# The mixers of a token tile in eleven steps instead of eight, with forgetting sums in PSUM of their own

### What does this kernel compute?

```python
def trunk_layer(x, ...):
    h = rmsnorm(x, g_attn)
    gq, gk, gv, gg, ga, fq, fk, fv, ff, mq, gates = split_cols(h @ w_in)
    log_a = log_sigmoid(ga @ gla_w_a2 + gla_b_a) / GLA_TAU
    o_gla, s_new = gla_recurrence(gq, gk, gv, log_a, gla_s0)     # blocks of 64 tokens
    o_gla = rmsnorm(o_gla, gla_g_out) * silu(gg)
    fq, fk = rmsnorm(fq, fox_g_q), rmsnorm(fk, fox_g_k)
    logf = log_sigmoid(ff + fox_b_f)
    c_all = cumsum(logf_all, axis=1)                             # the forgetting sums
    o_fox = fox_attention(fq, k_all, v_all, c_all[:, -T:], c_all)
    o_mem = mem_attention(rmsnorm(mq, mem_g_q), mem_k, mem_v)    # 256 memory tokens
    proj = einsum(stack([o_gla, o_fox, o_mem]), w_branch)
    x = x + einsum(sigmoid(gates), proj) @ w_out
    return x + peer_ffn(rmsnorm(x, g_ffn), peer_w_q, peer_sub_keys, peer_u, peer_v)

def one_block(xb):      # of peer_ffn: 128 tokens; top-16 of 8 heads chosen as idx, g
    u = take(u_tab, idx); a = gelu(einsum('thkd,td->thk', u, xb))
    return einsum('thk,thkd->td', g * a, take(v_tab, idx))
```

### What was edited?

The steps of `mix` ahead of the forgetting attention become 0 to 10 instead of 0 to 7, and the two behind it 11 and 12; the weight of a step stays 3. The work is spread anew over the steps. The forgetting sums are written to PB columns 512 to 527 instead of PC columns 0 to 15, so that the memory scores, which take all of PC, can be computed ahead of them. The means of squares are taken with a scale in the Square, so that one Sqrt serves 20 columns; the squares of the GLA output are summed by ScalarE itself, in four instructions with an accumulator, where ScalarE made one Square and VectorE one reduction.

```diff
 def mixer_steps(t):
-    steps = [("mix", t, k) for k in range(8)]
+    steps = [("mix", t, k) for k in range(11)]
...
-    return steps + [("mix", t, 8), ("mix", t, 9)]
+    return steps + [("mix", t, 11), ("mix", t, 12)]
...
-            if k == 2:
+            if k == 4:
...
+            if k == 6:
+                sp.wait_ge(s_trq, t + 1)
...
-        def forget_sums(T):
-            mm_(PC[:T, 0:FH], c.upto[:T, :T], ls[:T, 256:264], start=True, stop=True)
-            return mm_(PC[:, FH:2 * FH], c.ones[:T, :], ls[:T, 256:264], start=True, stop=True)
+        def forget_sums(ps, T):
...
-            if k == 3:
+            if k == 4:
...
-                pe.wait_ge(s_ls, t + 1)
-                forget_sums(T)
-                mm_(PA[:T, 0:256], c.upto16[:T, :T], ls[:T, 0:256], start=True, stop=True)
-                mm_(PA[:T, 256:512], c.after16[:T, :T], ls[:T, 0:256], start=True, stop=True)
-                for h in range(GH):
-                    ins = mm_(PA[:GDK, 512 + 2 * h:514 + 2 * h], ls[:T, h * GDK:(h + 1) * GDK], c.chunk16[:T, :],
-                              start=True, stop=True)
-                ins.then_inc(s_cum, 1)
-            if k == 4:
-                pe.wait_ge(s_aug, t + 1)
-                pe.wait_ge(s_eb, t + 1)
-                for h in range(FH):
-                    ins = tr_(PA[:AD, h * 128:h * 128 + T], q_aug[:T, h, :], c.ident[:T, :T])
-                ins.then_inc(s_trq, 1)
...
+            if k == 5:
...
-                keys_transposed(T).then_inc(s_trk, 1)
+                pe.wait_ge(s_z, t + 1)
...
-            if k == 5:
-                pe.wait_ge(s_qd, t + 1)
-                pe.wait_ge(s_qT, t + 1)
-                for h in range(2 * GH):
-                    ins = tr_(PA[:GDK, h * 128:h * 128 + T], qkd[:T, h, :], c.ident[:T, :T])
-                ins.then_inc(s_trg, 1)
+                pe.wait_ge(s_ls, t + 1)
+                forget_sums(PB[:, 512:528], T)
+                mm_(PA[:T, 0:256], c.upto16[:T, :T], ls[:T, 0:256], start=True, stop=True)
+                mm_(PA[:T, 256:512], c.after16[:T, :T], ls[:T, 0:256], start=True, stop=True)
+                for h in range(GH):
+                    ins = mm_(PA[:GDK, 512 + 2 * h:514 + 2 * h], ls[:T, h * GDK:(h + 1) * GDK], c.chunk16[:T, :],
+                              start=True, stop=True)
+                ins.then_inc(s_cum, 1)
+            if k == 6:
+                pe.wait_ge(s_aug, t + 1)
+                keys_transposed(T).then_inc(s_trk, 1)
+                pe.wait_ge(s_eb, t + 1)
+                for h in range(FH):
+                    ins = tr_(PA[:AD, h * 128:h * 128 + T], q_aug[:T, h, :], c.ident[:T, :T])
+                ins.then_inc(s_trq, 1)
+            if k == 7:
...
-            if k == 6:
+                pe.wait_ge(s_qd, t + 1)
+                pe.wait_ge(s_qT, t + 1)
+                for h in range(2 * GH):
+                    ins = tr_(PA[:GDK, h * 128:h * 128 + T], qkd[:T, h, :], c.ident[:T, :T])
+                ins.then_inc(s_trg, 1)
+            if k == 8:
...
-            if k == 7:
+            if k == 9:
...
             if k == 1:
...
-                a_(sq[:T, :], P[:T, CFQ:CFQ + 2 * BW], ACT.Square).then_inc(s_msqs, 1)
-                a_(sqm[:T, :], P[:T, CMQ:CMQ + BW], ACT.Square).then_inc(s_msqs, 1)
+                a_(sq[:T, :], P[:T, CFQ:CFQ + 2 * BW], ACT.Square, scale=FD ** -0.5).then_inc(s_msqs, 1)
+                a_(sqm[:T, :], P[:T, CMQ:CMQ + BW], ACT.Square, scale=MD ** -0.5).then_inc(s_msqs, 1)
...
+            if k == 2:
...
-                a_(st[:T, 20:36], st[:T, 0:16], ACT.Sqrt, bias=c.eps[:T, :], scale=1.0 / FD)
-                a_(st[:T, 36:40], st[:T, 16:20], ACT.Sqrt, bias=c.eps[:T, :], scale=1.0 / MD).then_inc(s_st, 1)
-            if k == 2:
+                a_(st[:T, 20:40], st[:T, 0:20], ACT.Sqrt, bias=c.eps[:T, :]).then_inc(s_st, 1)
+            if k == 4:
+                act.wait_ge(s_trm, t + 1)
+                nc.scalar.copy(mqT[:, :, :T], h3(PB[:, 0:512], MH)[:, :, :T]).then_inc(s_mqT, 1)
+            if k == 3:
...
-            if k == 3:
-                act.wait_ge(s_trm, t + 1)
-                nc.scalar.copy(mqT[:, :, :T], h3(PB[:, 0:512], MH)[:, :, :T]).then_inc(s_mqT, 1)
+            if k == 5:
+                act.wait_ge(s_mmax, t + 1)
+                for h in range(MH):
+                    ins = a_(pm[:T, h, :], PC[:T, h * NMEM:(h + 1) * NMEM], ACT.Exp, bias=mstat[:T, h:h + 1],
+                             accum_out=mstat[:T, MH + h:MH + h + 1])
+                ins.then_inc(s_pm, 1)
...
-            if k == 4:
+            if k == 6:
...
-                act.wait_ge(s_mmax, t + 1)
-                for h in range(MH):
-                    ins = a_(pm[:T, h, :], PC[:T, h * NMEM:(h + 1) * NMEM], ACT.Exp, bias=mstat[:T, h:h + 1],
-                             accum_out=mstat[:T, MH + h:MH + h + 1])
-                ins.then_inc(s_pm, 1)
-            if k == 5:
+            if k == 7:
+                act.wait_ge(s_trp, t + 1)
+                nc.scalar.copy(pmT[:, :, :T], h3(PB[:, :], MH * MT)[:, :, :T]).then_inc(s_pmT, 1)
...
-                act.wait_ge(s_trp, t + 1)
-                nc.scalar.copy(pmT[:, :, :T], h3(PB[:, :], MH * MT)[:, :, :T]).then_inc(s_pmT, 1)
+            if k == 8:
...
-            if k == 7:
+            if k == 9:
...
-                a_(sqm[:T, :], PC[:T, 0:512], ACT.Square).then_inc(s_gsq, 1)
-                act.wait_ge(s_gss, t + 1)
-                a_(st[:T, 44:48], st[:T, 40:44], ACT.Sqrt, bias=c.eps[:T, :], scale=1.0 / GDV).then_inc(s_gst, 1)
-            if k in (8, 9):
-                for n, b in (((0, 0), (1, 2)) if k == 8 else ((2, 1),)):
+                for h in range(GH):
+                    ins = a_(sqm[:T, h * GDV:(h + 1) * GDV], PC[:T, h * GDV:(h + 1) * GDV], ACT.Square,
...
-        def sums_added(T):
-            link(tt(out=cs[:T, :], in0=PC[:T, 0:FH], in1=carry[:T, :], op=ALU.add))
+        def sums_added(ps, T):
+            link(tt(out=cs[:T, :], in0=ps[:T, 0:FH], in1=carry[:T, :], op=ALU.add))
...
-            return tt(out=carry[:, :], in0=PC[:, FH:2 * FH], in1=carry[:, :], op=ALU.add)
+            return tt(out=carry[:, :], in0=ps[:, FH:2 * FH], in1=carry[:, :], op=ALU.add)
         def mix(t, k):
...
             if k == 1:
-                dve.wait_ge(s_msqs, 3 * t + 2)
-                nc.vector.tensor_reduce(out=st[:T, 0:16], in_=h3(sq[:T, :], 2 * FH), axis=AX.X, op=ALU.add)
-                nc.vector.tensor_reduce(out=st[:T, 16:20], in_=h3(sqm[:T, :], MH), axis=AX.X, op=ALU.add)\
-                    .then_inc(s_ss, 1)
...
             if k == 2:
...
+                dve.wait_ge(s_msqs, 3 * t + 2)
+                nc.vector.tensor_reduce(out=st[:T, 0:16], in_=h3(sq[:T, :], 2 * FH), axis=AX.X, op=ALU.add)
+                nc.vector.tensor_reduce(out=st[:T, 16:20], in_=h3(sqm[:T, :], MH), axis=AX.X, op=ALU.add)\
+                    .then_inc(s_ss, 1)
+            if k == 3:
...
-                dve.wait_ge(s_mq, t + 1)
+            if k == 4:
...
-                dve.wait_ge(s_kn, t + 1)
...
-            if k == 3:
+            if k == 5:
...
+                dve.wait_ge(s_ms, t + 1)
+                nc.vector.tensor_reduce(out=mstat[:T, 0:MH], in_=h3(PC[:T, :], MH), axis=AX.X, op=ALU.max,
+                                        negate=True).then_inc(s_mmax, 1)
+                dve.wait_ge(s_kn, t + 1)
...
-                sums_added(T).then_inc(s_aug, 1)
+                sums_added(PB[:, 512:528], T).then_inc(s_aug, 1)
...
+            if k == 6:
...
-            if k == 4:
...
-                dve.wait_ge(s_ms, t + 1)
-                nc.vector.tensor_reduce(out=mstat[:T, 0:MH], in_=h3(PC[:T, :], MH), axis=AX.X, op=ALU.max,
-                                        negate=True).then_inc(s_mmax, 1)
-            if k == 6:
...
-                dve.wait_ge(s_msqs, 3 * t + 3)
-                tt(out=sig[:T, :], in0=sig[:T, :], in1=P[:T, CG:CG + BW], op=ALU.mult)
...
-            if k == 7:
+            if k == 9:
+                dve.wait_ge(s_msqs, 3 * t + 3)
+                tt(out=sig[:T, :], in0=sig[:T, :], in1=P[:T, CG:CG + BW], op=ALU.mult)
...
-                dve.wait_ge(s_gsq, t + 1)
-                nc.vector.tensor_reduce(out=st[:T, 40:44], in_=h3(sqm[:T, :], GH), axis=AX.X, op=ALU.add)\
-                    .then_inc(s_gss, 1)
+            if k == 10:
...
```

More of the change, by code:

```diff
@@ L426, in layer @@
     s_att, s_dS, s_om, s_attc, s_S1, s_omem = (sem(n) for n in ("att", "dS", "om", "attc", "S1", "omem"))
-    s_og, s_gsq, s_gss, s_gst, s_S2, s_ogr, s_ogl = (sem(n) for n in ("og", "gsq", "gss", "gst", "S2", "ogr", "ogl"))
+    s_og, s_gst, s_S2, s_ogr, s_ogl = (sem(n) for n in ("og", "gst", "S2", "ogr", "ogl"))
     s_kTput = [sem(f"kTput{k}") for k in range(2)]
@@ L656, in mix @@
                 sp.dma_start(lf_dst[r, :], ls[:T, 256:264]).then_inc(s_lfout, 16)
-            if k == 4:
-                sp.wait_ge(s_trk, t + 1)
+            if k == 6:
+                sp.wait_ge(s_trq, t + 1)
```

(46 more changed lines are left out.)

### What does the profiler show before the change?

One profiled execution on the slowest core, in us unless ns is written; L12 is line 12 of the kernel. 1 busy time (PEld: TensorE's weight loads), 2 busy tenths in 40 slices (PEclk: granted clock), 3 DMA queues, 4 the chain that ended last, 5 costly groups with the idle time before them and its releaser, 6 DMA issues. The chain is left out here.

```text
span 4278.5 us, 33642 instructions
## 1 busy us (share of the span) xinstructions
PE 3132.1 (73%) x9987; PEld 1728.7 (40%) x9987; DVE 3031.9 (71%) x6251; ACT 1506.5 (35%) x3521; POOL 1234.4 (29%) x1122
## 2 busy tenths in 40 slices
PE   7686768776957779886686776667767577777776
PEld 3573447553434445443232444334424223322221
DVE  1216556668867769788887887778879976766676
ACT  1211453313145535422322653534432233333333
POOL 0002111123311223223333222333323444444433
PEclk9798769887977789997897887779888699999989
DMA  5478658899966679999998888789999999999988
GB/s 214 150 277 357 244 188 331 326 357 389 423 261 239 252 290 390 362 370 413 381 415 329 310 297 321 285 323 402 386 363 389 381 417 419 417 420 412 402 359 369
DMA packets 251579, 1457.92 MB, mean 341 GB/s; under 512 B 40116, under 2 KB 74932, under 8 KB 99524
## 3 DMA queue, kind: packets, MB, share of 16 engines
q0 software_dynamic: 156672, 1140.92, 67.0%
q1 hardware_dynamic: 94724, 314.85, 19.4%
HBM read 1403.66 MB, written 52.01 MB: 340 GB/s over the span
## 5 line engine op out<-in xcount | busy, mean ns | idle before, releaser
L1822 POOL DMA_INDIRECT c_ring<-in_uv,l_idx x1088 | 1227.5, 1128 | 3019.4 <-DVE l_ysb L1727 1905.5
L1182 PE MATMUL c_p_y<-c_ring,l_diag 128*128 128x512 f32 (+1 forms) x2104 | 1195.7, 712 | 544.6 <-ACT l_diag L1364 529.5
L1711 DVE CUSTOM_DVE_ANT_0 c_ring<-c_ring,l_h_cur 128x1024 f32<-128x1024 f32 x1088 | 1301.7, 1220 | 351.3 <-DMA c_ring<-in_uv,l_idx 343.0
L1182 PEld LDWEIGHTS c_p_y<-c_ring,l_diag 128*128 128x128 f32 (+1 forms) x2104 | 421.4, 215 | 1182.7 <-ACT l_diag L1364 737.3
L1727 DVE SCALAR_TENSOR_TENSOR l_ysb<-c_ring,l_wgt,l_ysb 128x1024 f32<-128x1024 f32 x562 | 720.6, 1282 | 16.2
L1353 ACT ACTIVATE l_gel<-l_dots 128x2 f32<-128x2 f32 x544 | 110.7, 203 | 1764.2 <-DVE l_dots L1711 1763.0
L1124 PE MATMUL c_PC<-c_area 128*128 128x128 f32 (+3 forms) x1024 | 261.4, 418 | 56.4 <-ACT c_area L1340 25.7
L1353 ACT ACT_TABLE_LOAD x203 | 260.4, 1283 | 75.5 <-DVE l_dots L1711 72.3
L1356 ACT ACTIVATE l_wgt<-l_gel,l_gw 128x1 f32<-128x1 f32 x1088 | 261.2, 287 | 17.8
L869 PE MATMUL c_PB<-c_area 128*128 128x451 f32 (+1 forms) x576 | 232.9, 561 | 9.1 <-DMA c_area<-in_w_in 9.1
L1124 PEld LDWEIGHTS c_PC<-c_area 128*128 128x128 f32 x1024 | 185.2, 203 | 130.9 <-DVE c_area L1645 29.5
(11 more groups left out here) (274 smaller groups left out, 3580.2 us busy)
## 6 DMA issues: line engine op xcount, KB each, us to landing
c_area<-in_w_gb SPq DMA_DIRECT2D x32, 2304.0 KB, 11.5
c_area<-in_w_in SPq DMA_DIRECT2D x32, 1804.0 KB, 11.3
c_area<-in_w_q SPq DMA_DIRECT2D x16, 2048.0 KB, 11.4
c_ring<-in_uv,l_idx POOLq DMA_INDIRECT x1088, 10.6
c_area<-in_w_out SPq DMA_DIRECT2D x8, 2048.0 KB, 11.0
proj<-c_area SPq DMA_DIRECT2D x64, 225.5 KB, 7.7
c_area<-proj SPq DMA_DIRECT2D x8, 1288.0 KB, 5.7
c_area<-in_x_all SPq DMA_DIRECT2D x16, 512.0 KB, 14.4
```

Source lines behind the costliest of these rows:

```text
L1182: ins = mm_(p_y[:T, e * 512:(e + 1) * 512], diag[:, j, :T], ring[:, j, D + e * 512:D + (e + 1) * 512], start=r == 0 and q == 0 and k == 0, ...
L1711: ins = nc.vector.tensor_tensor_reduce(out=ring[:, j, 0:D], in0=ring[:, j, 0:D], in1=h_cur[i % 2][:, :], scale=1.0, scalar=0.0, op0=ALU.mu ...
L1822: nc.gpsimd.indirect_dma_start(out=ring[:, j, :], out_offset=None, in_=t_in["uv"][:, :], in_offset=bass.IndirectOffsetOnAxis(ap=idx[:, hea ...
```

### What were the times without the change?

| | us |
|---|---|
| median of 3 runs | 4267.81 (4258.67 to 4275.96) |
| the profiled execution | 4280.29 |
| its span | 4278.5 |
| TensorE busy with matmuls | 3132.1 (73%) |
| VectorE busy | 3031.9 (71%) |
| ScalarE busy | 1506.5 (35%) |
| GpSimd busy | 1234.4 (29%) |
| VectorE, the dots of the pairs (1088 of 1220 ns) | 1301.7 |
| VectorE, values of the pairs added (562 of 1282 ns) | 720.6 |
| VectorE idle ahead of the dots, for gathered rows | 343.0 |
| GpSimd idle ahead of a gather, for VectorE's values | 1905.5 |
| GpSimd idle ahead of a gather, for TensorE's values | 591.1 |

### What did the forecast say?

Beside the mixers the plan's order was taken as the bound, neither engines nor memory being full. 48 us of waits plus 6 us for the reduction gave 54 us, 4214 us, eased to 4220 us, range 4155 to 4280.

### What happened to the run time?

Change in run time: -0.62%.

The changed kernel takes 4242.95 us in the median (4230.19 to 4264.43, 20 runs), the kernel before 4266.77 us in the same comparison: 23.8 us less, a ratio of 0.9938 with an interval of 0.9926 to 0.9951. The two profiled executions lie further apart (4280.29 and 4242.83 us), because that of before was a long one; about 14 us of the 37 us between the two traces are not the change's.

The account below looks back on a forecast made before the run.

Parts of the forecast that it names:

- What it can give back is VectorE's idle time inside the mixers: Mixer steps: some 120 us of VectorE idle time at stake, about 25 kept, half of the remaining 95 gained, 48 us.
- Most of the wait for the projection stays: At a group's first tile, four tiles: of 67.0 us idle, the stored projection's reload wait stays, leaving about 10 to gain.
- The reduction adds 6 us, and the four squares cost time that nobody waits for: Mixers: one removed reduction adds 6 us to the gain; four accumulator squares cost ScalarE time without delaying anyone.
- Three more steps a tile crowd the other steps into fewer pairs: Projection, gate and query stretches, DMA nearly full, give back all that is won and more: 4295 us; slower 0.09.
- The gathers' own rate swallows a little of the savings: Expert row gathers: their own rate swallows some savings, so a little is taken off the 54 us, 4214 becoming 4220 us.

### Why was the prediction right about the sign and wrong about the cause?

**The main cause.** The change makes the kernel faster mainly because the mixers of a tile are dealt over more pairs of expert rows. By the plan's own arithmetic 58 of the 544 pairs carry a mixer step instead of 47, and with the steps of the forgetting attention 121 instead of 112. Giving the old mixer steps a weight of 3.9 instead of 3 in the plan, with their work and their order untouched, gave a ratio of 0.9939 (0.9921 to 0.9958), the same as the whole change's 0.9938 (0.9926 to 0.9951). Taking the larger share back out of the changed kernel left 0.9967 (0.9955 to 0.998). The two parts don't add up: the new placing of the work gives 0.33% on the old share and nothing that can be measured on the new one. In every kernel with the larger share the plan also has VectorE add 559 rows of values instead of 562 and leaves the other three to TensorE (717.1 us after 720.6); that is a part of what the share does, and no run separates it.

**"What it can give back is VectorE's idle time inside the mixers."** This is the step that failed. The prediction expected that idle time to fall because other work comes between maker and user. It took 120 us as at stake, counted 48 of them as won, and put the forgetting attention at nothing. VectorE's waits in the mixer steps, with those for the forgetting sums and in the past tiles, were 203.7 us before and 178.6 us after, so 25 us less, and the wait ahead of the masks of the forgetting attention (VectorE adds the causal mask to a head's scores) took 27 us back. Nor did the new placing bring the 25 us: on the old share of the pairs it left those waits at 203.5 us, while the larger weight alone, with nothing placed anew, brought them to 172.1, and three empty steps in the old order to 159.2. What lowers them is that less of the mixers' work falls on a pair, not where the work stands among the steps.

**Most of the wait for the projection stays.** This was right in the main. Of 67.0 us ahead of the sums of squares 58.8 stood at four tiles, for the projection and for ScalarE's squares of it, which cost VectorE 1.5 to 1.9 us at each other tile; 43.7 us for the projection are still there, ahead of the instruction that now reads it first. That is less than the about 52 us that the squares leave of the 58.8; with the larger weight alone the 58.8 us became 49.6. The new order also brought a wait that the prediction did not have: 20.1 us, about 2.9 us at seven of nine tiles, for a small product that TensorE and ScalarE used to make while VectorE summed the squares.

**The reduction adds 6 us, and the four squares cost time that nobody waits for.** The reduction of 6.2 us is gone, and with it a wait of 1.6 us ahead of it. But ScalarE's squares take it 16.8 us where one took 5.3, and VectorE then waits 7.0 us for the square root instead of 4.1. On VectorE that leaves about 5 us; what the squares do to the time no run separates.

**Three more steps a tile crowd the other steps into fewer pairs.** It was named as the strongest way to a slower kernel, 4295 us. The cost exists: between the two traces three stretches beside projections and gates became 7.2, 4.4 and 7.9 us longer, though a fourth became 7.3 us shorter. But it is the smaller side of a trade. Before, a pair beside the mixers took 10.0 us with the DMA share at 0.71 (44 pairs, tiles 3 to 5), one beside gates, output and queries 7.2 us at 0.95, and one with nothing beside it 5.3 us at 1.00. The three stretches beside mixers became 43 us shorter, and all pairs with front work beside them 33 us on balance. The prediction read that slack off the profile and then asked only how the waits would change, not how many pairs share them.

**The gathers' own rate swallows a little of the savings.** The other way round: VectorE's idle time ahead of the dots, nearly all of it for gathered rows, fell by 47 us in the traces, from 351.3 to 304.2. With the larger weight alone the part for rows fell alike, from 343.0 to 299.4 us, and with the new placing alone only to 333.1. Where the pairs have nothing beside them it did not change (216.7 and 215.3 us); 20 of the 47 us lie in the stretch beside the mixers of tiles 6 to 8 (23.9 and 3.8 us).

**What was missed.** The keys of the forgetting attention queue behind the next tile's 1.8 MB or the gate weights' 2.3 MB. TensorE waited for them 9.6 us before and 25.9 us after, and with those loads moved behind the keys the changed kernel took 4222.96 us, 20 us less. That this comes near the forecast of 4220 us is chance, since it takes an edit that the forecast did not have. The old kernel gains 15 us from the same move, so this is not a fault of the change alone, but one that it made dearer.

**The size.** Forecast 4220 us, measured 4242.95, both inside the range of 4155 to 4280; the gain is half of the forecast, and that it came out with the right sign owes much to a side effect which the prediction had booked as a risk. How the pieces interact (why placing and share don't add) is settled only in part: the key wait explains most of the difference between the new placing and three empty steps (with the large loads moved behind the keys in both, the ratios are 0.9881 and 0.9872), not why the placing alone gains 0.33% without lowering the mixers' waits. Some of that is the reduction, the rest stays open.

### What carries over to other kernels?

When background work is dealt over the iterations of a main loop by hand-set weights, compare the length of an iteration in each kind of stretch with the one that the shared resource allows alone (here 10.0 us beside the mixers, 7.2 beside the gates, and 5.3 with nothing beside a pair) before moving any work: changing one weight may give what a redesign gives, and a redesign that adds steps changes the weights by the way. Test a reordering against its own number of empty steps. Where work is taken out from ahead of a wait, look for the wait that it covered. And where a prefetch is released just ahead of a chain of small urgent loads on the same queue, issue it behind them.

### What did the runs show of the hardware that was not expected?

Three loads of 1288, 260 and 256 KB, issued within 2 us on SyncE's queue, stood ahead of a key load of 99 KB that was used only 15.0 us after its issue, while the DMA share of the whole stretch from 1200 to 1600 us was 0.74. And the time is a poor sum of its parts here: issuing the large loads behind the keys is worth 20 us in the changed kernel, 15 in the one before, and 11 in the one before with three empty steps.
